# A fused two-layer encoder on eight cores: rotary passes placed in other steps, the conv output projection begun with six blocks, its last conv pieces in pairs

## The edit

- Rotary passes: those of unit 5 are spread over steps 1 to 6 of unit 4 (before: 2 to 6), and those of unit 6 over steps 0 to 3 of unit 5 as 3, 2, 2, 1 (before: steps 1 to 3 as 2, 3, 3). Unit 7's stay.
- wout begins with channels 0 to 5 of six tiles (36 products) ahead of any that needs channels 6 and 7; before, with three tiles (18 products).
- The last conv pieces run as pairs, the operations of the two taking turns, and are put ahead of tiles 0, 3 and 7 instead of 1, 3 and 5.
- Seeds in wout: tiles 3, 4, 5 of the first stretch, and the even ones of the others but (2, 0); before, the even ones of the last stretch alone. ScalarE makes seeds two tiles ahead instead of one, in all plain tiles.
- Each load of x waits for the pieces that it overwrites alone.
- In the opening norm the squares that GpSimd took in stretches 2 to 4 go to ScalarE; some multiplies of norms, block sums of weights and of activations move by a step.

```diff
@@ -44,7 +44,7 @@
-SQ = {0: ["AADAADAA", "AAPAAPDA", "APADAPAD", "APADAPAD", "APADAPAD"],
+SQ = {0: ["AADAADAA", "AAPAAPDA", "AAADAAAD", "AAADAAAD", "AAADAAAD"],
       1: ["AAAAAAAA"] * 4, 2: ["AAAAAAAA", "AAAAAAAA", "DADADADA", "AAAAAAAA"],
@@ -118,7 +118,9 @@
     six = {s: p[6][lo:hi] for s, (lo, hi) in enumerate(((0, 2), (2, 3), (3, 5), (5, 6), (6, 7), (7, 8), (8, 8), (8, 8)))}
-    last_rope = {0: (0, 2), 1: (2, 3), 2: (3, 4), 3: (4, 5)}
+
+    rope_steps = {4: {1: (0, 1), 2: (1, 2), 3: (2, 4), 4: (4, 5), 5: (5, 7), 6: (7, 8)}, 5: {0: (0, 3), 1: (3, 5), 2: (5, 7), 3: (7, 8)},
+                  6: {0: (0, 2), 1: (2, 3), 2: (3, 4), 3: (4, 5)}}
     steps = [(u, s) for u in range(8) for s in range(STEPS[u])]
@@ -144,8 +146,8 @@
         first, m = (2, 5) if n == 8 else (1, 3)
-        if u == 6:
-            yield from ropes[7][last_rope[s][0]:last_rope[s][1]]
+        if u in rope_steps:
+            yield from dve[slice(*rope_steps[u].get(s, (0, 0)))]
         elif first <= s < first + m:
@@ -168,6 +170,8 @@
              (2, 1): [("F", 0, 3)], (2, 3): [("F", 1, 3)]}
+
+CONV_PAIRS = {(0, 0): 2, (0, 3): 4, (0, 7): 6}
@@ -648,7 +652,7 @@
-        seeds = {"wo": lambda tt, lo, oc: tt == 1 and oc % 2 == 0 or tt > 1 and oc not in (1, 3), "wout": lambda tt, lo, oc: tt == 3 and oc % 2 == 0,
+        seeds = {"wo": lambda tt, lo, oc: tt == 1 and oc % 2 == 0 or tt > 1 and oc not in (1, 3), "wout": lambda tt, lo, oc: 2 < oc < 6 if tt == 0 else oc % 2 == 0 and (tt, oc) != (2, 0),
                  0: lambda tt, lo, oc: True, 1: lambda tt, lo, oc: oc % 2 == 0}
@@ -985,8 +989,8 @@
-                for oc, cs in [(0, range(6)), (1, range(6)), (2, range(6)), (0, (6, 7)), (1, (6, 7)), (2, (6, 7))] * (tt == 0) + \
-                        [(oc, range(8)) for oc in range(3 if tt == 0 else 0, 8)]:
+                for oc, cs in ([(oc, range(6)) for oc in range(6)] + [(oc, (6, 7)) for oc in range(6)]) * (tt == 0) + \
+                        [(oc, range(8)) for oc in range(6 if tt == 0 else 0, 8)]:
                     if tt and oc == (4 if tt == 1 else 3):
@@ -1345,7 +1349,7 @@
                 for i in range(len(every_tile) + 2):
-                    for x in every_tile[max(i + 1, seeded):i + 2] if i else every_tile[seeded:2]:
+                    for x in every_tile[max(i + 2, seeded):i + 3] if i else every_tile[seeded:3]:
                         if seeds[stage](x[1], x[2], x[4]):
@@ -1463,9 +1467,14 @@
             quads_act("win")
-            for i in range(2, 6):
+            for oc in (3, 4):
+                seed_act(e, "wout", 0, 0, 512, oc)
+            for i in (2, 3):
                 conv_act(e, *conv_pieces(3)[i])
-            tiles_act("wout", 3, [(tt, tt, 0, 512) for tt in range(4)])
+            seed_act(e, "wout", 0, 0, 512, 5)
+            for i in (4, 5):
+                conv_act(e, *conv_pieces(3)[i])
+            tiles_act("wout", 3, [(tt, tt, 0, 512) for tt in range(4)], 6)
             quads_act(1)
@@ -1637,10 +1646,10 @@
                     for oc in range(8):
-                        if stage == "wout" and tt == 0 and oc in (1, 3, 5):
-                            for i in (oc + 1, oc + 2):
-                                for k in range(3):
-                                    conv_dve(e, *conv_pieces(3)[i], k)
+                        if stage == "wout" and (tt, oc) in CONV_PAIRS:
+                            for k in range(3):
+                                for i in (0, 1):
+                                    conv_dve(e, *conv_pieces(3)[CONV_PAIRS[tt, oc] + i], k)
                         add_dve(e, stage, tt, 0, 512, oc)
@@ -1725,7 +1734,7 @@
                         square_dve(p2, 2)
-                        if k > 4:
+                        if k > 3:
                             a_sums(e, p2, 1)
@@ -1736,7 +1745,7 @@
                         weight_sum_2(e, q.w)
-                    if p2 and p2.kind == "up" and k > 4:
+                    if p2 and p2.kind == "up" and k > 3:
                         a_sums(e, p2, 3)
@@ -1763,9 +1772,12 @@
-            conv_ops = [(*p, i) for ip in range(4) for p in conv_pieces(ip)[:2 if ip == 3 else 4] for i in range(3)]
+            conv_ops = [(*p, i) for ip in range(3) for p in conv_pieces(ip) for i in range(3)]
+            conv_ops += [(*p, i) for i in range(3) for p in conv_pieces(3)[:2]]
             conv_first = {7: 0, 8: 3, 9: 6, 10: 9, 11: 12, 12: 12, 13: 12, 14: 15, 15: 18, 16: 21, 17: 24, 18: 24, 19: 24, 20: 27, 21: 30,
-                          22: 33, 23: 34, 24: 34, 25: 39, 26: 42}
+                          22: 33, 23: 35, 24: 36, 25: 39, 26: 42}
+
+            conv_late = {22: 1, 24: 3, 25: 3}
@@ -1774,31 +1786,30 @@
                 if k == 1:
-                    for c in CH[:2]:
+                    for c in CH[:3 if stage == "win" else 2]:
                         norm_apply_dve(e, gi, 3, c)
-                elif k == 2:
-                    for c in CH[5 if stage == "win" else 7:]:
-                        norm_apply_dve(e, gi, 3, c)
+                elif k == 2 and stage != "win":
+                    norm_apply_dve(e, gi, 3, CH[7])
                 if stage == "win" and k > 7:
-                    conv_some(min(conv_first[k - 1] + 2, conv_first[k]), conv_first[k])
+                    conv_some(min(conv_first[k - 1] + conv_late.get(k - 1, 2), conv_first[k]), conv_first[k])
                 if k == 1:
-                    for c in CH[2:5 if stage == "win" else 7]:
+                    for c in CH[3:] if stage == "win" else CH[2:7]:
                         norm_apply_dve(e, gi, 3, c)
                             h_sums_dve(e, gi, 1, j, i)
-                if stage != "win" and 3 < k < 7:
+                if stage != "win" and k in (3, 4):
                     for i in (1, 2, 3):
-                        a_sums(e, quads[stage][k - 4], i)
+                        a_sums(e, quads[stage][k - 3], i)
                 if stage == "win" and k > 6:
-                    conv_some(conv_first[k], min(conv_first[k] + (2 if k < 25 else 3), conv_first[k + 1]))
+                    conv_some(conv_first[k], min(conv_first[k] + conv_late.get(k, 2), conv_first[k + 1]))
@@ -1811,11 +1822,11 @@
                                 h_sums_dve(e, 2, 0, j, i)
-                    if k == 1 and oc in (3, 4):
-                        weight_sums(e, weights["win", 0, win_parts[0][oc - 3]], "dve")
-                    if k == 1 and oc > 4:
-                        for c in CH[3 * oc - 15:3 * oc - 12]:
+                    if k == 1 and 3 < oc < 7:
+                        for c in CH[3 * oc - 12:3 * oc - 9]:
                             norm_apply_dve(e, 2, 2, c)
+                    if k == 1 and oc in (3, 7):
+                        weight_sums(e, weights["win", 0, win_parts[0][oc // 4]], "dve")
                 norm_pairs_dve(e, 2, tt)
@@ -2062,9 +2073,9 @@
                     e.wait_ge(*at("C21", quads["win"][-1].n))
-                for ch in (6, 7):
-                    for part in (1, 2, 3):
-                        e.wait_ge(*at("z", ch, part))
+
+                for ch, part in [(), ((6, 2), (7, 2)), ((7, 3),), ((6, 3), (7, 3))][k]:
+                    e.wait_ge(*at("z", ch, part))
                 e.wait_ge(*at("xs", k))
```

## The computation

```
x = x + dilated_attention(rms_norm(x))      # 15 heads of 64, QK-norm, rotary, three dilations, W_o
x = x + down(relu(up(rms_norm(x)))**2)      # d_ff = 4096
b, c, u = split(rms_norm(x) @ w_in, 3)
y = conv3(c * u)                            # centred, depthwise, width 3
x = x + (b * y) @ w_out
x = x + down(relu(up(rms_norm(x)))**2)
return rms_norm(x)
```

## The kernel as it stood

| | before |
|---|---|
| time, median of 3 runs (lowest to highest) | 1407.65 us (1406.7 to 1407.97) |
| profiled execution: time, span of its slowest core | 1406.78 us, 1405.2 us |
| spans of the eight cores | 1398.6 to 1405.2 us |
| granted TensorE clock of the eight cores | 0.983 to 0.988 |
| PE busy | 1337.5 us (95%) |
| DVE (VectorE) busy | 989.0 us (70%) |
| ACT (ScalarE) busy | 758.1 us (54%) |
| POOL (GpSimd) busy | 86.5 us (6%) |
| PE on the chain that ended last | 79% of the span |

### Its profile

How to read it: one execution, slowest core, us unless ns; L and a number is a source line. 1 busy time by engine, 2 the same in 40 slices (tenths; PEclk the granted TensorE clock), 3 DMA queues, 4 the chain that set the end, 5 groups by cost and what they waited for, 6 DMA issues and landing times.

```text
span 1405.2 us, 24471 instructions; the slowest of 8 cores (1398.6 to 1405.2 us)
## 1 busy us (share of the span) xinstructions
PE 1337.5 (95%) x6730; PEld 623.0 (44%) x6730; DVE 989.0 (70%) x1631; ACT 758.1 (54%) x1287; POOL 86.5 (6%) x142
## 2 busy tenths in 40 slices
PE   5999998889999999999999999979999999999997
PEld 2545553334444444444444444434444444444445
DVE  3666557767877677676577688878777677676567
ACT  3556667688761552643757345425651642733765
POOL 3100000210000000000000000000000000000011
PEclk9999999879999999999999999999999999999998
DMA  9842343580022222222234222233022222222216
GB/s 256 199 115 77 116 84 97 149 242 16 1 37 41 45 46 46 46 46 46 45 91 105 42 50 46 39 67 120 16 46 46 45 38 41 44 45 46 46 31 240
DMA packets 28754, 105.19 MB, mean 75 GB/s; under 512 B 3800, under 2 KB 6096, under 8 KB 25424
## 3 DMA queue, kind: packets, MB, share of 16 engines
q0 software_dynamic: 16640, 58.89, 23.3%
q1 hardware_dynamic: 11440, 44.21, 9.6%
q10 hardware_dynamic: 544, 0.52, 0.1%
HBM read 131.96 MB, written 12.71 MB: 103 GB/s over the span
## 4 chain that ended last, share of the span: by engine, by line
PE 79%; DVE 9%; issue 6%; ACT 2%; DMA 2%; DVEq 1%; ACTq 0%; SPq 0%; POOLq 0%
PE psum L698 77%; PE psum L320 2%; DVE arena L370 2%; DVE arena L1479 2%; DVE arena L1176 1%; DMA arena<-wdn 1%; ACT arena L1232 1%; DVE psum L1479 1%; DVE arena L1202 1%; DVE arena L1180 1%; DVE arena L1118 1%; DVE arena L1050 1%; DMA arena<-xT 1%; DVE arena L1098 1%; DMA arena<-xs 0%
## 5 line engine op out<-in xcount | busy, mean ns | idle before, releaser
L698 PE MATMUL psum<-arena 128*128 128x512 bf16 (+6 forms) x6558 | 1303.9, 365 | 47.6 <-DVE arena L1479 10.1
L698 PEld LDWEIGHTS psum<-arena 128*128 128x128 bf16 (+2 forms) x6558 | 605.5, 101 | 743.3 <-issue 134.5
L1479 DVE TENSOR_TENSOR arena<-arena 128x512 bf16<-128x512 bf16 (+4 forms) x296 | 196.2, 679 | 31.5 <-ACT arena L1323 16.5
L1479 DVE TENSOR_TENSOR arena<-arena,psum 128x512 f32<-128x512 f32 (+1 forms) x248 | 173.5, 716 | 56.3 <-PE psum L698 53.0
L1437 ACT ACTIVATE psum<-psum 128x512 f32<-128x512 f32 x144 | 83.8, 582 | 230.3 <-DVE arena L1479 164.4
L1479 DVE TENSOR_TENSOR psum<-arena,psum 128x512 f32<-128x512 f32 x144 | 100.1, 695 | 153.2 <-PE psum L698 153.0
L1396 ACT ACTIVATE arena<-psum 128x512 bf16<-128x512 f32 x192 | 114.1, 594 | 76.3 <-PE psum L698 76.3
L1454 ACT COPY arena<-psum 128x512 f32<-128x512 f32 x144 | 84.4, 586 | 106.9 <-PE psum L698 106.3
L1232 ACT CAST arena<-psum 128x512 bf16<-128x512 f32 (+2 forms) x124 | 81.1, 670 | 57.7 <-PE psum L698 51.6
L329 ACT ACTIVATE arena<-arena 128x512 bf16<-128x512 f32 (+1 forms) x148 | 81.9, 591 | 48.3 <-DVE arena L1050 33.6
L370 DVE SCALAR_TENSOR_TENSOR arena<-arena 128x512 bf16<-128x512 f32 (+1 forms) x136 | 90.8, 729 | 16.7 <-ACT arena L365 16.7
(11 more groups left out here) (56 smaller groups left out, 539.7 us busy)
## 6 DMA issues: line engine op xcount, KB each, us to landing
arena<-wup POOLq DMA_DIRECT2D x32, 512.0 KB, 5.2
arena<-wdn POOLq DMA_DIRECT2D x32, 512.0 KB, 5.1
arena<-xT SPq DMA_DIRECT2D x8, 1024.0 KB, 23.9
arena<-arena SPq DMA_DIRECT2D x32, 256.0 KB, 3.8
arena<-scr SPq DMA_DIRECT2D x30, 256.0 KB, 4.0
arena<-xT POOLq DMA_DIRECT2D x6, 1024.0 KB, 12.4
arena<-win POOLq DMA_DIRECT2D x12, 512.0 KB, 5.1
outT<-arena SPq DMA_DIRECT2D x12, 512.0 KB, 4.3
```

The costliest lines, as they stand in the source:

```text
L698: return e.matmul(out, lhsT=l, rhs=r, start=first, stop=last, skip_group_check=True)
L1479: e.tensor_tensor(out=out, in0=in0, in1=in1, op=op).then_inc(*up(*key))
```

## On the chip

The kernel now needs 1.3% less time.

| | before | after |
|---|---|---|
| time, median | 1407.81 us | 1389.34 us |
| ratio of times | | 0.9868, 95% interval 0.9845 to 0.989 |
| profiled execution: time, span of the slowest core | 1406.78 us, 1405.2 us | 1390.61 us, 1389.1 us (core 5) |
| spans of the eight cores | 1398.6 to 1405.2 us | 1379.4 to 1389.1 us |
| PE, DVE, ACT busy | 1337.5, 989.0, 758.1 us | 1331.5, 978.8, 770.2 us |

The kernel became 18.5 us faster, 1.3%. The prediction had 10.9 us, 1396.8 us, with a range that ended at 1390.5.

The account below looks back on a forecast made before the run. The prediction took TensorE, 95% busy, to bound the kernel, so only its idle stretches could shrink. Its terms, -6.9 - 4 - 1 - 1 + 2 = -10.9 us, gave 1396.8 us, range 1390.5 to 1403 us.

Parts of the forecast that it names:

- the conv term: End of the conv: all three stretches where TensorE stands still go away, -6.9 us.
- the three waits that the rows showed: TensorE at the conv's end: 2.27 and 2.21 us for gates of channels 6 and 7, 2.37 us for a bank.
- the clock: Attention: granted clock of 0.82 may stay higher with less idle time of TensorE, -1 us.
- The mechanism named for it: Conv's end: 18 more products, 4.6 us, outlast both gate waits; later pieces, ScalarE's adds of three tiles and pairs help VectorE.
- The attention: TensorE's waits of 3.22, 2.41 and 2.75 us behind VectorE's rotary passes shrink, -4 us; higher clock there, -1 us.
- the rotary passes of two units: Attention, before scores of units 5 and 6: fewer passes at about 1.0 us each, -4 us together.
- The give-back: New waits, as ScalarE's seeds stand on the path and wait for the reloaded x: +2 us.
- The path to a slower kernel: wout: ScalarE delays each following tile by half a microsecond over 24 tiles, +12 us, about 1409 us; chance of slower 0.04.
- Opening, sums and end: Opening with VectorE without GpSimd beside it, and moved sums and multiplies at the quads' starts: some -1 us together.

## Afterwards

### Why the prediction was right in direction and too small

The prediction was 1396.8 us, 10.9 us less than before; the kernel took 1389.3 us, 18.5 us less. Point by point:

**The main cause: the order of VectorE's conv work.** Over half of the gain lies in the stretch from the conv's last norm to the first norm behind the output projection, 182.6 us before and 170.7 after. With that order alone put back (last pieces one by one in their old places, multiply-adds in their old steps) the kernel took 1399.6 us and gave back some 10 us. With only that order and the narrower waits of the reloads of x left of everything that the change does at the conv's end, the stretch still took 170.5 us. Running the pieces in pairs is worth 2.3 us of it (173.0 us without); the rest belongs to the new places of the pieces and of the multiply-adds, which bring forward what TensorE needs first and were not put back singly.

**The size of the conv term, the step that failed.** I took 6.9 us off there, the three waits that the rows showed, and stopped. The waits were the right ones, and they went but for 0.7 us. The stretch with the rest of the output projection became 12.6 us shorter. Two things were left out. Behind each wait TensorE ran part of its products at the lower clock, with 0.86 granted on core 0 over 25 us: 53 products at 245 ns and 8 at 430 ns on core 5, where they now take 218 ns, 3.1 us. And at the start of the stretch TensorE waited some 3 us for VectorE's sums and norm multiplies, of which under 1 us is left; this I had folded into 1 us for all moved operations. I applied the clock to the attention, where the rows showed it, and not to the conv, where 69 products in 17.74 us showed it as well: at full speed they take 15 us.

**The mechanism named for it was wrong.** I wrote that 36 products instead of 18 ahead of the first gate would cover the gate waits, and that seeds would relieve VectorE. With three tiles begun ahead instead of six the kernel took 1390.0 us and the stretch 170.8; with the seeds put back, 1388.9 and 169.9. Neither gives anything that these times can tell from nothing (about 3 us) or that the stretch shows, and with both gone the stretch was 170.5, since with the new order the gates end 0.23 us behind 18 products. The arithmetic was off as well: the 4.6 us for 18 more products came from a row in which they were slowed, and at 218 ns they are 3.9 us, less than the 4.48 us of gate waits. With VectorE's old order and the six tiles TensorE did not wait for a gate any more, but it waited 3.0 us for a seed and 2.9 us for a bank; six tiles, seeds and early loads of x together were worth 0.7 us there (1399.6 us, against 1400.3 with these three put back as well). Six tiles in the old order without the new seeds were not run, so it stays open what the head start by itself would have given.

**The attention.** I took 5 us off, 4 for the rotary passes of two units and 1 for the clock. With the passes put back the kernel took 1393.5 us, so they gave 4 us of the total: right in size. The three waits of TensorE that I started from, 3.22, 2.41 and 2.75 us, became 2.11, 1.26 and 0.49 on core 0. One input was misread: I took a pass for 1.0 us, from a row of four operations in 4.10 us of which only three are passes; a pass takes 1.22 us. What I did not foresee is what follows. In the trace the stretch became shorter by 4.5 to 6.7 us on four of the eight cores, by 3.1 us on one, and longer by 2.5 to 3.7 us on three. The passes end earlier, so 3 MB of loads of x start ahead of a broadcast of two 256 KB transfers that VectorE waits for, up to 8.6 us. With those loads held back until the broadcast had landed the kernel took 1385.3 us, and no core had the wait. The three long cores had also lost some 4 us before those loads began, at a granted clock of 0.89 in 205 to 250 us where the other five had 0.96 to 1.00.

**The give-back.** I added 2 us for waits of TensorE on ScalarE's seeds and the reloaded x. In the changed kernel these did not come. The path to a slower kernel that I named, ScalarE late for every following tile, shows in no run. A single wait for a seed does: 3.0 us with VectorE's old order, and 1.5 us with the pairs undone.

**Opening, sums and end.** 1 us was taken off for all of it. The opening gave 1.8 us (48.7 to 46.9), the first MLP 1.0, the end 1.3. The parts of these were not tried singly, so which of the moved squares, sums and seeds made them stays open, as does whether the narrower waits of the reloads are needed for the new order.

By the medians over the cores the sum is 20.6 us, 9.7 more than the 10.9: the conv term with what follows it 5.7 us too small, the give-back of 2 us that did not come, 3.3 us more from opening, MLPs and end than was taken, and 1.3 us less from the attention. The kernel's time is that of its slowest core, whose attention took 274.8 us against the median of 267.2, partly by the broadcast and partly by the clock; this is why less than 20.6 us was measured. With the loads of x held back, and the broadcast's wait gone, the ratio was 0.9846 instead of 0.9868, a gain of some 21.7 us.

### What to carry to other kernels

The stalls of TensorE cost more here than their length: price what stands behind a stall too, by comparing the mean of the products behind it with that in a full stretch. When an in-order engine feeds another, look first at what its queue does ahead of the operand that is needed. Moving work there gave some 10 us here, while more work to hide the wait behind, and less work on the engine, added nothing once that was done; and where it was not done, the waits that they removed made room for another one of 3.0 us. When work ends earlier, ask which bulk transfers it releases, and whether a small transfer that someone waits for is now issued behind them. Before pricing an operation from a merged row, ask for it by form: here one of four was of another kind.

### What the runs showed of the hardware

A broadcast of two 256 KB transfers landed in 3.7 us (the median of the two, core 5) when the loads of x came after it and in 11.3 us when the issue of five loads of x, 3 MB, had begun 3 us ahead of it, though the two come from different queues (SyncE's and GpSimd's). The Trainium skill ("DMA: Bandwidth & Descriptors", Queues, rings and completion order) has each DMA engine take turns between the queues packet by packet. No row here shows the turns themselves. The measured threefold time says that a small transfer does not stay quick beside a large one, whatever the turns.

The same instructions waited the same to 0.01 us in two kernels (2.27 and 2.21 us for the gates), while the attention's length differed by up to 10 us between cores of one execution. That spread has two sources in the traces: the wait for the broadcast, 2.4 to 8.6 us, and the granted clock of 205 to 250 us, 0.89 on the three longest cores and 0.96 to 1.00 on the others, though each core runs the same instructions.
